# A block of convolutions, gated scans and an MLP on eight cores: work of three stages put in another order

**Profiler page.** One profiled execution on the slowest core, in us unless ns is written; L12 is line 12 of the kernel. 1 busy time (PEld: TensorE's weight loads), 2 busy tenths in 40 slices (PEclk: granted clock), 3 DMA queues, 4 the chain that ended last, 5 costly groups with the idle time before them and its releaser, 6 DMA issues.

```text
span 933.2 us, 14435 instructions; the slowest of 8 cores (919.2 to 933.2 us)
## 1 busy us (share of the span) xinstructions
PE 852.5 (91%) x6114; PEld 557.7 (60%) x6114; DVE 559.3 (60%) x722; ACT 451.8 (48%) x673; POOL 54.6 (6%) x71
## 2 busy tenths in 40 slices
PE   4578999999999799999999989999869789999996
PEld 1343344333665454666677745565758678888885
DVE  3383777745274763777888971627554575555644
ACT  4547786234540320289886223434555364445442
POOL 0001111110000000122320000000000000000000
PEclk9789999989999999999999999999888979999998
DMA  7977434554121002000020110010220826555621
GB/s 188 317 264 247 148 106 142 172 190 170 46 91 48 1 1 57 1 1 2 1 62 11 46 46 1 1 46 1 91 91 1 288 84 248 204 182 201 221 76 46
DMA packets 33988, 96.55 MB, mean 103 GB/s; under 512 B 3585, under 2 KB 20610, under 8 KB 27906
## 3 DMA queue, kind: packets, MB, share of 16 engines
q1 hardware_dynamic: 28676, 76.76, 24.9%
q0 software_dynamic: 5248, 18.88, 6.3%
HBM read 94.57 MB, written 1.05 MB: 102 GB/s over the span
## 4 chain that ended last, share of the span: by engine, by line
PE 66%; DVE 15%; ACT 10%; DMA 5%; issue 3%; SPq 1%; POOL 0%; POOLq 0%; DVEq 0%; ACTq 0%
PE pb L1706 22%; PE pb L2207 9%; PE pb L2219 9%; PE pb L1922 3%; PE pb L1704 2%; PE pb L2065 2%; DMA arena<-in_ada_w 2%; PE pb L1781 2%; DVE arena L1503 2%; DMA arena<-in_mlp_w 2%; PE pb L1793 2%; PE pb L1685 2%; PE pb L1936 2%; PE pb L1988 1%; PE pb L1808 1%
## 5 line engine op out<-in xcount | busy, mean ns | idle before, releaser
L1706 PE MATMUL pb<-arena 128*128 128x512 f16 (+2 forms) x1296 | 275.3, 362 | 5.8 <-DVE affA L1139 3.2
L1706 PEld LDWEIGHTS pb<-arena 128*128 128x128 f16 x1296 | 122.7, 99 | 155.6 <-issue 53.7
L615 ACT ACTIVATE arena<-pb 128x256 f32<-128x256 f32 (+2 forms) x112 | 56.7, 526 | 189.9 <-PE pb L1706 141.7
L1704 PE MATMUL pb<-arena 128*128 128x256 f16 (+1 forms) x960 | 114.7, 279 | 1.9 <-ACT arena L615 1.4
L1704 PEld LDWEIGHTS pb<-arena 128*128 128x128 f16 x960 | 94.7, 99 | 27.9 <-issue 10.0
L2207 PE MATMUL pb<-arena 128*128 128x256 f16 x768 | 88.5, 276 | 1.2 <-ACT arena L1010 1.2
L2219 PE MATMUL pb<-arena 128*128 128x256 f16 x768 | 86.3, 273 | 0.0
L2207 PEld LDWEIGHTS pb<-arena 128*128 128x128 f16 x768 | 76.0, 99 | 11.4 <-issue 1.4
L2219 PEld LDWEIGHTS pb<-arena 128*128 128x128 f16 x768 | 75.1, 98 | 9.0 <-DVE arena L1659 0.3
L1624 DVE SCALAR_TENSOR_TENSOR arena<-arena 128x2048 f16<-128x2048 f32 x16 | 36.7, 2292 | 33.7 <-ACT arena L993 33.7
L993 ACT ACTIVATE arena<-arena 128x2048 f16<-128x2048 f32 x16 | 30.6, 1910 | 38.7 <-PE pb L2219 34.3
(11 more groups left out here) (265 smaller groups left out, 1216.3 us busy)
## 6 DMA issues: line engine op xcount, KB each, us to landing
arena<-in_mlp_w SPq DMA_DIRECT2D x32, 1024.0 KB, 7.7
arena<-in_ada_rest POOLq DMA_DIRECT2D x32, 512.0 KB, 4.3
arena<-in_x_cols SPq DMA_DIRECT2D x8, 1024.0 KB, 11.3
arena<-in_ada_w SPq DMA_DIRECT2D x4, 2048.0 KB, 23.7
arena<-in_w_out SPq DMA_DIRECT2D x8, 512.0 KB, 5.5
arena<-in_Fm POOLq DMA_DIRECT2D x8, 256.0 KB, 7.0
arena<-in_w_q SPq DMA_DIRECT2D x2, 1024.0 KB, 7.0
arena<-in_w_k SPq DMA_DIRECT2D x2, 1024.0 KB, 6.6
```

The source lines that it names most:

```text
L615: ins = act.activation(d, s, func, scale=1 / WS)
L1704: mm = pe.matmul(pb[:, u % 2, 0:WIDTH[e]], hT[:, k, hs, c0:c0 + P], w[:, ws, k, 0:WIDTH[e]], **flags)
L1706: mm = pe.matmul(pb[:, u % 2, 0:n], w[:, ws, k, P * tile:P * tile + P], hT[:, k, hs, c0:c0 + n], **flags)
```

**Timings so far.**

| | before |
|---|---|
| median of the runs | 934.91 us |
| profiled execution: its time | 934.95 us |
| profiled execution: span of its slowest core (core 6) | 933.2 us |
| spans of the 8 cores | 919.2 to 933.2 us |
| TensorE busy | 852.5 us (91%) |
| VectorE, ScalarE busy | 559.3 us (60%), 451.8 us (48%) |
| chain that ended last, by engine | PE 66%, DVE 15%, ACT 10%, DMA 5%, issue 3% |

**Task.**

```python
def token_mixer(h_ctx, h_lat, p, rows, need_ctx_out):
    z_ctx = h_ctx @ p['w_in']
    z_lat = h_lat @ p['w_in']
    ...
    y_hy = hyena_group(z_lat[..., :HY_COLS], p)          # gated long convolution by a filter
    lq, lk, lv, lli, llf = mlstm_prep(to_col_major(z_lat[..., OFF_ML:OFF_RG], rows), p)
    hm, _ = mlstm_dirs(lq, lk, lv, lli, llf, ml_states, True)   # 4 heads x 128, both directions
    hm = from_col_major(heads_to_tokens(hm), rows)
    la, lb = rglru_prep(z_lat[..., OFF_RG:OFF_RG + RG_WIDTH], p)
    hr, _ = rglru_dirs(la, lb, rg_states)
    y_lat = merge_groups(y_hy, hm, ..., hr, ..., p, h_lat.dtype)   # head norms, gates, @ w_out
    return y_ctx, y_lat

def modulate(t, g, m, i):
    return rmsnorm(t, g) * (1.0 + m[:, :, i + 1]) + m[:, :, i]

def reference(x, c, ctx, c_ctx, ada_w, ...):
    mod = (jax.nn.silu(c) @ ada_w[l] + ada_b[l]).reshape(B, 1, N_MOD, D)
    hx = modulate(x, norm1_g[l], mod, 0)
    ...
    x = x + mod[:, :, 2] * y_lat
    x = x + mod[:, :, 5] * sq_relu_mlp(modulate(x, norm2_g[l], mod, 3), mlp_w1[l], mlp_w2[l])
    return rmsnorm(x, final_g)
```

**Modification.** In the first stage ScalarE computes the first filter decays ahead of the first norm rows, `split_hi(0)` and the `affine` parts move forward, VectorE finishes the modulation ahead of its third filter step, and the sums of the second token block stand two to five matmuls earlier in the projections. For the second long convolution the convolution of `V2` is done at the end of the first one, and the split of `rgx` and `v01` stands elsewhere. In the heads the last key convolution is cut into three parts with `own_outputs(1)` and `states(2)` between them, the splits of `w_out` are spread over `weighted_keys` and `states`, and `own_decays(2)` stands inside a projection unit. In the tail the heads' norms are taken in two groups (three heads, then the last), half of the turned outputs is made ahead of part of the output projection, and the loads of `gml`, `mlp_w1`, `mlp_w2` and `x_own` are issued at other points; `gmlb` gets another place in the arena. The arithmetic is the same.

```diff
-SUMS = {0: {20: (1, 0)}, 1: {6: (1, 1), 10: (1, 2), 20: (1, 3)}, 2: {1: (2, 0), 5: (2, 1), 10: (2, 2), 17: (2, 3)},
+SUMS = {0: {18: (1, 0)}, 1: {1: (1, 1), 5: (1, 2), 15: (1, 3)}, 2: {1: (2, 0), 5: (2, 1), 10: (2, 2), 17: (2, 3)},
...
-        gmlb = rows[:, 2 * NH:3 * NH, D - P:D]
+        gmlb = view(WB + 32, [NH, P])
...
             sp.wait_ge(S("p_mm"), LAST["k23"])
-            for i, k in enumerate(WORD):
+
+            def load_wo(i):
                 if i >= 4:
                     sp.wait_ge(S("wo_hi"), i - 3)
-                sp.dma_start(wos[i], dr["w_out"][P * k:P * k + P, :].rearrange("p (a n) -> p a n", a=2)
+                sp.dma_start(wos[i], dr["w_out"][P * WORD[i]:P * WORD[i] + P, :].rearrange("p (a n) -> p a n", a=2)
                              ).then_inc(S(f"wo_in{i % 4}"), 16)
-            sp.wait_ge(S("wo_lo"), KT)
-            sp.dma_start(gmlb, dr["gml"].rearrange("a (h n) -> a h n", h=NH).broadcast_to([P, NH, DH])).then_inc(S("gml_in"), 16)
-            sp.dma_start(XO, dr["x_own"].rearrange("p (k t) -> p k t", k=KT)).then_inc(S("tail_in"), 16)
-            sp.wait_ge(S("p_mm"), len(UNITS))
 
...
-            for s in range(2):
-                load_w1(s)
-
-            sp.wait_ge(S("o_hm"), NH)
-            sp.wait_ge(S("o_sq"), 2 * NH)
-            for s in range(2):
-                load_w2(s)
+            for i in range(6):
+                load_wo(i)
+
+            sp.wait_ge(S("k_cv"), NH)
+            sp.dma_start(gmlb, dr["gml"].rearrange("a (h n) -> a h n", h=NH).broadcast_to([P, NH, DH])).then_inc(S("gml_in"), 16)
+            sp.wait_ge(S("w_lo"), len(GROUPS))
+            load_w1(0)
+            sp.wait_ge(S("p_mm"), LAST["o01"])
+            load_w1(1)
+            load_wo(6)
+            load_wo(7)
+
+            sp.wait_ge(S("st_mm"), 40)
+            load_w2(0)
+            sp.wait_ge(S("st_mm"), 20 * NH)
+            load_w2(1)
+            sp.wait_ge(S("wo_lo"), KT)
+            sp.dma_start(XO, dr["x_own"].rearrange("p (k t) -> p k t", k=KT)).then_inc(S("tail_in"), 16)
             for s in range(2, NSTEP):
                 sp.wait_ge(S("w1_lo"), s - 1)
                 load_w1(s)
...
-            square(0, 1)
-            group_rows(0)
-            root(0)
             act.wait_ge(S("filter_in"), 16 * 8)
             decay(0)
             filter_step(0)
+            square(0, 1)
+            group_rows(0)
             ada_rows(0)
+            root(0)
             filter_step(1)
             ada_rows(1)
+            split_hi(0)
+            affine(0, 0)
             filter_step(2)
-            split_hi(0)
+            affine(0, 1)
+            ada_rows(2)
             filter_step(3)
-            affine(0, 0)
-            ada_rows(2)
-            affine(0, 1)
+            affine(0, 2)
             ada_rows(3)
-            affine(0, 2)
             affine(0, 3)
-            filter_step(4)
             square(1, 0)
             square(1, 1)
+            filter_step(4)
             latent_rows("x1v0", 0)
+            group_rows(1)
             filter_step(5)
-            group_rows(1)
             root(1)
             filter_step(6)
             square(2, 0)
...
-                            act.wait_ge(S("zp_free"), 3)
+                            act.wait_ge(S("zp_free"), 4)
...
-            def weighted_keys(h):
+            def weighted_keys(h, beside=()):
...
+                    if i == 1:
+                        for w in beside:
+                            wo_hi(w)
...
             split_hi(G["o23"])
             output_gates("o01", 0)
-            weighted_keys(2)
+            weighted_keys(2, beside=(0, 1))
             output_gates("o01", 1)
             head_squares(1)
             own_decays(2)
             key_silu(3)
-            wo_hi(0)
-            output_gates("o23", 0)
-            wo_hi(1)
             wo_hi(2)
             wo_hi(3)
-            weighted_keys(3)
+            output_gates("o23", 0)
+            weighted_keys(3, beside=(4, 5))
             output_gates("o23", 1)
             head_squares(2)
             own_decays(3)
-            for i in range(4, KT):
-                wo_hi(i)
-            act.activation(MR[:, 0:1], eps_c[:], ACT.Sqrt).then_inc(S("y_rs"), 1)
-            head_squares(3)
-            act.wait_ge(S("o_sq"), 2 * NH)
-            act.wait_ge(S("y_rs"), 1)
-            act.activation(MR, MS, ACT.Sqrt, scale=1.0 / DH, bias=eps_c[:]).then_inc(S("y_rs"), 1)
-            for q in range(2):
+
+            def roots(hs):
+                r, of = (a.rearrange("p (t h) -> p t h", t=2)[:, :, hs] for a in (MR, MS))
+                act.wait_ge(S("o_sq"), 2 * hs.stop)
+                act.activation(r, of, ACT.Sqrt, scale=1.0 / DH, bias=eps_c[:]).then_inc(S("y_rs"), 1)
+
+            def y_high(q):
                 act.wait_ge(S("y_tr"), q + 1)
...
+            roots(slice(0, 3))
+            wo_hi(6)
+            wo_hi(7)
+
+            act.wait_ge(S("st_mm"), 20 * NH)
+            w1_hi(0)
+            w1_hi(1)
+            y_high(0)
+            head_squares(3)
+            roots(slice(3, 4))
+            y_high(1)
+            w2_hi(0)
+
             def root_of_sum(n):
 
                 act.wait_ge(S("n2_mm"), 2 * n + 1)
                 act.activation(RSQ, pb[:, 0 if n else 6, 0:OWN // 4], ACT.Sqrt, scale=1.0 / D, bias=eps_c[:]
                                ).then_inc(S("n2_rs"), 1)
-
-            w1_hi(0)
-            w2_hi(0)
 
             for k in range(KT):
...
-            w1_hi(1)
...
             filter_step(2)
             modulation(1)
             normed(0, 1)
-            filter_step(3)
-            split_lo(0)
             half_precision(0, 0)
             modulation(2)
+            split_lo(0)
+            modulation(3)
+            filter_step(3)
             half_precision(0, 1)
-            modulation(3)
             half_precision(0, 2)
             half_precision(0, 3)
...
                     dve.wait_ge(S("hy_done"), 1)
-                    for i, (dst, ready) in enumerate(((U, LAST["x1t1"]), (V2, LAST["vt1"]))):
-                        dve.wait_ge(S("p_ev"), ready)
-                        conv(dst, 3, col("hyc", 3 * (3 + 2 * i), 3), ZP[i]).then_inc(S("zp_free"), 1)
+                    conv(U, 3, col("hyc", 3 * 3, 3), ZP[0]).then_inc(S("zp_free"), 1)
                     dve.wait_ge(S("zp_free"), 4)
                     gated(1)
...
                     dve.scalar_tensor_tensor(GG2, GL, 1.0, GG2, ALU.add, ALU.mult).then_inc(S("rg_g2"), 1)
+                    split_lo(G["v01"])
                 dve.wait_ge(S("hy_x1"), 4 * j + 4)
                 turned_groups(j)
                 if j == 0:
                     split_lo(G["rgg"])
                     dve.wait_ge(S("f_spec"), 16)
-                else:
-                    split_lo(G["v01"])
                 dve.wait_ge(S("hy_xt"), 4 * j + 4)
                 products(j, 0)
                 for i in range(1, 4):
                     products(j, i)
                     turned_own(j, i - 1)
+                if j == 0:
+                    split_lo(G["rgx"])
                 turned_own(j, 3)
                 if j == 0:
-                    split_lo(G["rgx"])
+
+                    dve.wait_ge(S("p_ev"), LAST["vt1"])
+                    conv(V2, 3, col("hyc", 3 * 5, 3), ZP[1]).then_inc(S("zp_free"), 1)
                 else:
...
+            def last_key_conv(part):
+
+                wc, zz, n = col("mlc", 4 * (NH + 3), 4), ZK[1], L // 2
+                dst = KX[1][:, n:2 * n]
+                if part == 0:
+                    dve.wait_ge(S("p_ev"), FIRST["k01"] + (NB + 1) * 4)
+                    ch(dve.memset(zz[:, 1 + L:L + 3], 0.0))
+                    ch(dve.tensor_scalar(dst, zz[:, n:2 * n], wc[:, 0:1], None, ALU.mult))
+                for k in ((1, 2), (3,), ())[part]:
+                    ch(dve.scalar_tensor_tensor(dst, zz[:, n + k:2 * n + k], wc[:, k:k + 1], dst, ALU.mult, ALU.add))
+                if part == 2:
+                    conv(KX[1][:, L:LT], 4, wc, ZKC[1], n=TC).then_inc(S("k_cv"), 1)
+
...
-            def states(h):
...
                 for g in range(NCORES):
+                    if g < len(between):
+                        wo_lo(between[g])
...
             key_conv(3, 0)
             own_keys(2)
             own_queries(1)
-            key_conv(3, 1)
+            last_key_conv(0)
             own_outputs(1)
+            last_key_conv(1)
             states(2)
+            split_lo(G["o23"])
+            last_key_conv(2)
             own_scores(2)
-            split_lo(G["o23"])
             own_queries(2)
-            own_keys(3)
-            own_outputs(2)
             dve.wait_ge(S("p_mm"), LAST["k23"])
             dve.wait_ge(S("cn_y"), 1)
             for at in (0, 6):
                 src = CV[:, at // 3:at // 3 + 2, :]
                 ch(dve.tensor_copy(yT[:, at:at + 2, 0, :], src))
                 dve.tensor_tensor(yT[:, at:at + 2, 1, :], src, yT[:, at:at + 2, 0, :], ALU.subtract).then_inc(S("c_lo"), 1)
```

(104 more changed lines are left out.)

**Estimate beforehand.** The prediction took the kernel as bound by TensorE, with only its idle stretches to win. Its terms summed to 27 us, giving 908 us, set to 910 for a lower clock and new short waits; the range was 900 to 922.

**Outcome.** New time over old: 0.9622, so faster.

The changed kernel takes 899.36 us (898.08 to 899.88, four runs), against 934.91 before: a ratio of 0.9622, with a 95% interval of 0.9608 to 0.9637. All eight cores end earlier, between 890.6 and 896.3 us in the profiled execution (919.2 to 933.2 before). Slow executions, in which the cores of a die ran at a lower granted clock, are left out of all times, ratios and means.

A forecast was written before the change was run, and what follows sets the result against it.

The forecast's parts named there:

- Heads: Heads: of TensorE's 9.5 us idle between 665 and 712, 7 us come back, plus 3 us before from the cut key convolution.
- Some of it will be lost to a lower granted clock: Whole kernel: a lower granted clock and new short waits take back some gain, so 910 us instead of 908.
- the strongest counter-case: Whole kernel: TensorE's clock 3% lower on average and VectorE's moved work delaying evacuations eat the gain; slower, near 939 us.
- Tail: Tail: earlier weight loads and half the turned outputs made early let VectorE's scaled outputs begin near 736, 8 us gained.
- the second MLP step: MLP behind the tail: the second step finds its weights already split, 2 us more gained.
- Second convolution: Second convolution: TensorE's 4.2 us idle from 300 to 316; convolution work moves into waits, v01 split earlier; 5 us gained.
- First stage: First stage, 36 to 72: TensorE idle 10.5 us, but transfers 86% busy and clock 0.81, so only 2 us gained.

**Why the prediction was wrong.**

The forecast was 910 us, between 900 and 922; the kernel took 899.36 instead of 934.91, just outside the range. The direction and the places were right. The main cause of the gain of 35.6 us is the new order of the work in the heads and the tail: with that part alone the kernel took 908.71 us, 25.6 less than the kernel before, measured beside it at 934.35. It worked in two ways: on the slowest core TensorE waits 14.6 us less there, and it does the same matmuls in 12.3 us less, because the stretches at half clock that came with its longer waits are gone. The forecast had only the first of the two.

**Heads: 10 us forecast, 17.1 measured. This is the step that failed.** I took TensorE's idle time (9.5 us between 665 and 712) as the most that could be won there, with 3 us ahead of it, and counted its busy time as fixed. The waits did come back, 9.0 us. But the same 235 matmuls also took 29.65 us instead of 37.72, because the granted clock went from 0.79 to 1.00. The clock was in the row that I had quoted (0.78), and I did not ask what had put it there. The trace of the kernel before says: with each of three waits, of 2.68, 2.63 and 5.54 us, came a stretch at 1.2 GHz. With one wait of 2.63 us put back in the changed kernel, the clock fell to 0.50 for 6.8 us and the kernel took 903.92 us. With that wait filled by matmuls whose results are not used, the clock stayed at 1.00, and the stretch from the head's scores to its outputs shrank from 15.0 to 12.2 us, where the changed kernel takes 10.6: 1.6 us were the wait and 2.8 the clock. The time of the whole kernel did not fall with it, 903.41 us; only the spans averaged over cores and runs did, from 899.0 to 897.6. The kernel before itself, with such matmuls in five of its waits, took 928.37 us instead of 934.35, though it did more work.

The Trainium skill has a case of this on the page "TensorE: Matmul & The Clock Gate", in the section "HAM oscillation — how this bites in real kernels": a tile's matmuls are over sooner than the wait for the next data, and behind that wait the next tile starts at the low clock. The trace agrees for the longer waits: the three in the heads of the kernel before, on VectorE and not on a transfer, each brought a stretch at 0.50, from 665.1, 682.1 and 699.2. Waits of up to 1.15 us in the same place of the changed kernel brought none.

**"Some of it will be lost to a lower granted clock": the wrong way round.** I took 2 us off the sum for it and for new waits, and the strongest counter-case rested on a clock 3% lower. The clock rose, from 0.957 to 0.976 on the slowest core. TensorE's busy time fell by 13.5 us of 852.5, more than a third of the whole gain of that core, and by 11.2 us on average over the cores. My terms, meant as waits, summed to 27 us; the waits that went away came to 23.4, and the 13.5 of the clock stood in no term.

**Tail: 8 us for earlier weight loads and turned outputs, and 2 for the second MLP step; 9.8 and 0.5 measured.** The first term held, in its mechanism too. I had expected the output projection to end 4 us earlier than in the kernel before (742.99) and VectorE's scaled outputs to start 8 us earlier, ahead of the projection's end. Reckoned from the end of the heads, the projection ends 5.0 us earlier (16.9 us instead of 21.9), VectorE starts 10.3 us earlier (13.1 instead of 23.4), and its last scaled output is done 0.9 us behind the projection's end instead of 4.7. What the term did not name is the clock: of the 9.8 us 5.6 were waits and 4.2 busy time at a clock of 1.00 instead of 0.89. The early loads are needed for it: with the loads put back late, the changed kernel took 908.42 us, 9.1 more, since the scaled outputs were then done 4.5 to 8.1 us behind the projection's end, and the half clock that came with that wait lasted 10.2 to 17.1 us.

The second term had no row behind it. The first 96 MLP matmuls take 12.89 us in the chain of the kernel before, which looks like a wait for weights; TensorE was busy for all of it, at a clock of 0.83, and after the change it still was, at 0.86, for 12.1 us. What costs time there is the clock that falls in the norm ahead of it, and the change did not remove that: every core still has 3.4 us of half clock there, where it was 3.4 to 10.2.

**Second convolution: 5 us forecast, 7.1 measured.** The waits came back as forecast, 5.3 us; the rest, 1.8, is busy time, again at a better clock (0.93 before between 316.7 and 342.4, 1.00 after).

**First stage: 2 us forecast, 2.3 measured.** It is 3.6 us of waits less 1.3 of busy time. Here the transfers stayed 82% busy, as before, and the clock did not rise (0.88 and 0.89 up to the first projection).

With first stage and second convolution alone the kernel took 926.53 us, 8.9 less than the kernel before beside it (935.47); with the 25.6 of heads and tail this makes 34.6 of the 35.6, so at most 1 us is owed to their meeting.

What stays open: the changed kernel differs from before in a dozen places of the heads, and their shares of the 9.0 us of waits were not parted, beyond the one wait put back. In the tail, what the early turned outputs and the split of the heads' norms gave was not run without each other either.

**What to carry to other kernels.**

A long wait of the busiest engine can cost more than its length: here 2.63 us of waiting brought 6.8 us at half clock, and filling the wait took 2.8 us off the stretch even though the wait's own time stayed. In the windows of a trace look at the granted clock behind each wait of TensorE, and count half of the work done in a half-clock stretch as part of what removing the wait can win. A group of matmuls that takes twice its usual time with the engine busy throughout is a clock to be explained, not a wait for data. When work ahead of a late transfer is made shorter, issue the transfer earlier too: here a weight load that held VectorE up by 3.8 us on the slowest core of the kernel before cost 9.1 us once the projection ahead of it ended earlier.

**What the runs showed of the hardware.**

- One wait of 2.63 us on TensorE came with 6.8 us at half clock, on all eight cores; waits of 0.74 to 1.15 us in the heads of the changed kernel left it at 1.00.
- Whether the results are used does not matter to the clock: 22 matmuls of 128x256 with unused results in the same wait kept it at 1.00.
- Once no half-clock stretch is left, the cores agree: from head 2's first turn to the end of head 3's outputs all eight took 45.0 us, where they had differed by 3.4 us. Before, the three cores with 20.4 us at half clock there took 62.0 us, and the five with 17.0 took 58.6 to 58.9; this is 3.4 of the 14.0 us between the fastest and the slowest core.
- Of the remaining spread most lies in the first stage: the first convolution started between 242.7 and 248.3 us on the eight cores of the changed kernel. In that stage the changed kernel and the two kernels with one wait back are the same, and yet the slowest core left the second convolution 2.8 us later in one of them.
